# The reads times the decay on GpSimd instead of VectorE, and the first update ahead of the low-rank exponentials

### Which function is being tuned?

```python
p = proj + (token_shift(proj) - proj) * mu            # r | k | v | w_down | a_down
decay = exp(-exp(w_log));  a = sigmoid(a0 + ad @ a_lora_up)
kk = normalize(k * k_k);   k = k * (1 + (a - 1) * k_a)
# per head, state S (64 x 64), for each of 4096 tokens:
S_t = S_{t-1} diag(w_t) + (S_{t-1} a_t) b_t^T + v_t k_t^T     # a_t = -kk, b_t = kk * a
y_t = S_t r_t
# then group norm, r*k bonus, gate, output projection, residual, final RMSNorm
```

### Which lines change?

GpSimd's head and ScalarE's order.

GpSimd's `head`, which prepares the next block, gets two products more behind its decayed new keys: the reads times the decay, one for each half of the heads. They wait for the outputs of the block in work (`y_ps`), which read `LA`, and for the second exponential. VectorE no longer forms them. The Gram products wait for `read_ready` beside `lhs_ready`. In ScalarE's `run`, `take_u(0)` goes ahead of both halves of the low-rank exponentials.

```diff
-DVE_OWN = 14
+DVE_OWN = 12
...
-            head_pool = signal("head_pool", 1)
+            head_pool = signal("head_pool", 2)
+            read_ready = signal("read_ready", 1)
...
                     s.wait(lhs_ready, 1)
+                    s.wait(read_ready, 1)
...
                     if ahead:
                         take_group(n + 1, 2)
+                    take_u(0)
                     if ahead:
                         exp_low_rank(0)
-                    take_u(0)
-                    if ahead:
                         exp_low_rank(1)
...
-                def head(n):
+                def head(n, first=False):
...
+                    if not first:
+                        s.wait(y_ps, NC)
+                    hd.wait(exps_ready, 2)
+                    for e in range(2):
+                        h = half(e)
+                        hd(nc.gpsimd.tensor_tensor(LA[e][h, :, :, 1], chunks(mix[h, 0:4]), chunks(sig[h, 0]), ALU.mult),
+                           read_ready if e else head_pool)
                     hd.end("pool head")
...
-                head(0)
+                head(0, True)
...
-                    s.wait(exps_ready, 2)
-                    for e in range(2):
-                        h = half(e)
-                        s(nc.vector.tensor_tensor(LA[e][h, :, :, 1], chunks(mix[h, 0:4]), chunks(sig[h, 0]), ALU.mult), hold=False)
```

### What did one profiled run look like?

How to read it: one execution, slowest core, us unless ns; L and a number is a source line. 1 busy time by engine, 2 the same in 40 slices (tenths; PEclk the granted TensorE clock), 3 DMA queues, 4 the chain that set the end, 5 groups by cost and what they waited for, 6 DMA issues and landing times.

```text
span 2626.6 us, 74898 instructions
## 1 busy us (share of the span) xinstructions
PE 2547.5 (97%) x30741; PEld 2102.5 (80%) x30741; DVE 1520.5 (58%) x3199; ACT 1163.3 (44%) x2626; POOL 484.0 (18%) x622
## 2 busy tenths in 40 slices
PE   6999999999999999999999999999999999999995
PEld 6777777777778888888888888888888888888883
DVE  2412121212157677777767777776677777667774
ACT  3324242323225455544445554454455445445542
POOL 3210101010121112211211121121112112111210
PEclk8999999999999999999999999999999999999997
DMA  8632322323210001000000101000010100001000
GB/s 338 255 112 81 110 93 99 102 90 112 81 65 10 26 29 39 26 34 26 26 26 26 42 26 34 26 26 26 26 42 26 34 26 26 26 26 42 26 18 25
DMA packets 68706, 153.08 MB, mean 58 GB/s; under 512 B 3977, under 2 KB 37342, under 8 KB 66398
## 3 DMA queue, kind: packets, MB, share of 16 engines
q1 hardware_dynamic: 63134, 130.08, 14.1%
q0 software_dynamic: 1680, 11.01, 1.0%
q10 hardware_dynamic: 3632, 7.87, 0.8%
HBM read 98.61 MB, written 50.33 MB: 57 GB/s over the span
## 4 chain that ended last, share of the span: by engine, by line
PE 74%; DVE 16%; ACT 4%; issue 3%; DMA 1%; DVEq 0%; SPq 0%; ACTq 0%
PE banks L949 20%; PE banks L355 16%; PE banks L984 9%; PE banks L387 8%; PE banks L932 7%; PE banks L1004 6%; DVE SM L1587 2%; DVE LA L1570 2%; DVE LA L1576 2%; PE banks L960 1%; PE banks L1112 1%; DVE t L1467 1%; DVE mix L1438 1%; DVE kk L1474 1%; DVE stmp L1519 1%
## 5 line engine op out<-in xcount | busy, mean ns | idle before, releaser
L949 PE MATMUL banks<-xT,w 128*128 128x128 f32 x5232 | 634.0, 279 | 0.0
L949 PEld LDWEIGHTS banks<-xT,w 128*128 128x128 f32 x5232 | 598.3, 192 | 31.1 <-issue 27.1
L1255 ACT ACTIVATE LX<-banks 128x512 f32<-128x512 f32 (+1 forms) x384 | 184.9, 524 | 642.6 <-DVE WT L1532 436.5
L355 PE MATMUL banks<-xT,w 128*128 128x256 f32 x2048 | 448.3, 381 | 4.8 <-ACT xT L475 4.8
L355 PEld LDWEIGHTS banks<-xT,w 128*128 128x128 f32 x2048 | 391.3, 191 | 65.3 <-issue 10.5
L932 PE MATMUL banks<-xT,w 128*64 128x128 f32 x6944 | 420.1, 274 | 0.0
L932 PEld LDWEIGHTS banks<-xT,w 128*64 128x64 f32 x6944 | 380.3, 137 | 6.3
L984 PE MATMUL banks<-wo,Y 128*128 128x512 f32 x512 | 234.3, 601 | 4.7 <-DVE Y L1492 4.7
L387 PE MATMUL banks<-wo,yc 128*128 128x512 f32 x512 | 224.8, 592 | 0.0
L672 DVE TENSOR_SCALAR gate<-gate 128x1024 f32<-128x1024 f32 x16 | 11.1, 694 | 367.7 <-ACT gate L495 367.7
L1532 DVE TENSOR_TENSOR WT<-banks,level_mask 128x256 f32<-128x256 f32 x256 | 102.6, 422 | 187.7 <-PE banks L1004 179.7
(11 more groups left out here) (185 smaller groups left out, 3587.6 us busy)
## 6 DMA issues: line engine op xcount, KB each, us to landing
x_in<-in_x SPq DMA_DIRECT2D x16, 1024.0 KB, 7.4
xr<-in_x SPq DMA_DIRECT2D x32, 512.0 KB, 4.3
xt_dram<-xT SPq DMA_DIRECT2D x32, 512.0 KB, 8.6
h_dram<-xr SPq DMA_DIRECT2D x32, 512.0 KB, 2.6
xT<-xt_dram SPq DMA_DIRECT2D x32, 512.0 KB, 3.3
gate_row<-h_dram SPq DMA_DIRECT2D x32, 512.0 KB, 4.3
out<-gate_row SPq DMA_DIRECT2D x32, 512.0 KB, 2.6
w<-in_w_in POOLq DMA_DIRECT2D x8, 1088.0 KB, 10.9
```

What stands on the lines that cost most here:

```text
L355: last = nc.tensor.matmul(bank[t // 2][:, (t % 2) * T1:(t % 2 + 1) * T1], w1[:, k, t * P:(t + 1) * P], xT[:, k, :], start=(k == 0), stop=( ...
L949: last = (by_halves if halves else nc.tensor.matmul)(bank[b][:, q * P:(q + 1) * P], w2[:, k, (t0 + q) * P:(t0 + q + 1) * P], xT[par][:, k, :],
L1255: s(nc.scalar.activation(to, of, ACT.Copy), lx_ready, hold=False)
```

### How long did it take before?

| what | value |
|---|---|
| median of 3 runs | 2629.35 us (2628.88 to 2630.71) |
| profiled execution, its own time | 2628.31 us |
| its span in the trace | 2626.6 us |
| TensorE matmul busy | 2547.5 us, 97% |
| VectorE busy | 1520.5 us, 58% |
| ScalarE busy | 1163.3 us, 44% |
| GpSimd busy | 484.0 us, 18% |
| granted TensorE clock, mean | 0.988 |
| chain that ended last, by engine | PE 74%, DVE 16%, ACT 4%, issue 3%, DMA 1% |

### What happened to the run time?

The kernel needs nearly the same time, 0.20% more.

The changed kernel takes 2633.57 us (median of 20 runs, 2632.36 to 2635.78), the kernel before 2628.62 us (20 runs, 2626.83 to 2630.71): ratio 1.0020, 95% interval 1.0013 to 1.0027. The prediction was 2614 us.

The account below looks back on a forecast made before the run. The prediction took TensorE, nearly never idle in each of the second pass's 32 blocks, to bound the kernel. 2629.35 - 10 (Gram products) - 6 (first update) = 2613, taken as 2614 us, range 2606 to 2624.

Parts of the forecast that it names:

- What the change adds stays off the path.: Ahead of the Gram products: GpSimd's two added products end near 1519.7, 2 us before the Gram products could start.
- TensorE waits 10.6 us for the decayed keys, so about 10 us can come back.: Gram products, line 1112: without VectorE's reads the decayed keys come 1.4 us earlier, but only about 10 us comes back.
- The update ahead of the exponentials gives 6 us.: First update, ahead of line 1058: out about 0.8 us sooner, so 0.2 us a block, 6 us, is gone.
- The way to the other side: GpSimd's products and VectorE's replaced keys stretch each other; Gram products wait 0.7 us longer; about 2645 us; slower 0.07.

### Why was the prediction wrong?

**The main cause.** GpSimd's two new products run at the same time as VectorE's scaled replaced keys (`t`) and their decay (`BK`), whose two inputs lie in SBUF as GpSimd's do, and VectorE stands still meanwhile: its instructions end 0.55 us behind the end of a GpSimd product. The first instruction goes from 0.72 to 1.65 us on average, the pair behind it from 1.37 to 2.28 us: 1.83 us a block added to VectorE, where taking the reads away saved 1.37 us. The decayed keys that TensorE's Gram products (the products of keys and reads with decayed keys, early in each block) wait for come later, not sooner, and that wait grows from 10.6 to 20.7 us. Moved alone, the reads made the kernel 11.7 us slower (2641.05 against 2629.32 us). With the same products formed by GpSimd for nobody, and VectorE still forming its own, it took 2712.19 us, some 55 us of it from the standstill and some 25 from a lower clock behind the longer waits; with fills that only write, in the products' place, VectorE's two instructions kept 0.69 and 1.40 us and the kernel took 2633.15 against 2629.11 us. The Trainium skill, "SBUF — State Buffer", section "Who interferes with whom", says that a VectorE instruction with two SBUF inputs contends with a GpSimd instruction that reads SBUF, and not with one that only writes it; the traces agree, 1.64 us beside the products and 0.69 us beside the fills.

**"What the change adds stays off the path."** This step failed: the added products cost VectorE 1.83 us a block on the path. It asked only when GpSimd's result would be ready, about 2 us ahead of need, and that was right: the reads were done 2.8 us before the Gram products began, and nothing waited for them. It did not ask what VectorE would be doing while GpSimd read, and assumed VectorE's durations as they were.

**"TensorE waits 10.6 us for the decayed keys, so about 10 us can come back."** Too small. With the reads formed by no engine the kernel took 2595.20 us, 26.3 us less than with VectorE forming them and all else alike. In the block looked at, the Gram products started 0.52 us after the start of the transposes ahead of them instead of 1.02, and the first step of the inverse came another 0.13 us sooner; the wait row showed 0.31 us. A row of idle time counts only what no matmul covers, and here the Gram products began 0.20 us before the transposes had ended. The prediction also left out a second wait for VectorE, at the first step of the inverse, which the kernel before has in about every other block (`W` is that step's input):

```profile
PE banks L1004 <- DVE W L1544: 13.1, 17, 5.8
```

Without the reads it is 7.7 us in 3 waits. The price list is thus: 2595.2 us without the reads, 26.3 us for them on VectorE, 38.4 us on GpSimd (2633.6).

**"The update ahead of the exponentials gives 6 us."** Right, and a little small: ScalarE's new order alone gave 7.8 us (2621.51 against 2629.32 us), with the idle time ahead of the products behind the update down from 10.4 us in 32 waits to 2.3 us in 2, where the prediction had left about 0.1 us a block standing. It hides part of the loss: -7.8 and +11.7 make +3.9 us, where the whole change gave +5.0 us.

**The way to the other side** was named as GpSimd's and VectorE's instructions stretching each other so that the reads arrive last, at 2645 us. The stretching was found on VectorE; but the reads did not arrive last. Its time was 11 us too high, since it had VectorE's keys ready early and the Gram products waiting 0.7 us longer, where they waited 0.33 us longer (20.7 - 10.6 us over 31 blocks).

**What the profile before had shown.** The kernel before has the same collision in its first block, where GpSimd's decayed new keys run late (timeline, kernel before):

```profile
769.48 3.40 POOL L1375 TENSOR_TENSOR BK<-k,egi 64x512 f32<-64x512 f32 x2 [2.04 <-ACT egx L1227]
...
771.79 1.64 DVE L1475 SCALAR_TENSOR_TENSOR t<-kk,sig 128x512 f32<-128x512 f32 x1
```

That is the instruction that lasts 0.69 us in the fills' trace and 1.66 us in the changed kernel. In the blocks after the first, GpSimd was done before it began. The same view shows a clamp of 128x512 at 1.27 us beside a GpSimd product, and the same clamp at 0.43 us later in the block:

```profile
1504.15 1.04 POOL L1368 TENSOR_TENSOR rn<-kk 128x512 f32<-128x512 f32 x1 [20.42 <-DVE kk L1451]
...
1504.20 1.27 DVE L1456 TENSOR_SCALAR sig<-sig 128x512 f32<-128x512 f32 x1
...
1507.42 0.43 DVE L1456 TENSOR_SCALAR sig<-sig 128x512 f32<-128x512 f32 x1
```

The clamp has one tensor input, in SBUF. No run took GpSimd's product away beside it, so that GpSimd held it is read from this trace and not tested.

### What carries over to other kernels?

Before work goes from VectorE to GpSimd, lay GpSimd's new stretch over VectorE's timeline, and expect a standstill of whatever VectorE instruction has both inputs in SBUF there; here 1.37 us saved cost 1.83 us. Look first for instructions of one form with two durations in the profile before (0.69 and 1.64 us): the GpSimd work beside the long ones is the suspect. Do not take the idle time of TensorE ahead of one wait for all that taking away its cause can give: the row had 10 us, 26 us were measured, as matmuls overlapped and a second wait hung on the same engine.

### What did the runs show of the hardware?

- The standstill is recorded inside VectorE's instruction and not as idle time before it: 1.66 us at line 1483 with no wait shown ahead of it.
- VectorE instructions with one input in PSUM were not held: beside GpSimd's decayed new keys (1516.08 to 1519.07 in the changed kernel) the state sums took 0.88 us for two and the token shift 1.13 us for four, as they did at other times without GpSimd (0.88 and 1.13 us earlier in the same block).
- GpSimd's fills of 64x512 took 0.52 us each, its products of that size 1.57 us on average; VectorE's products of the same size took 0.69 us.
- With GpSimd's products added and read by nobody, TensorE waited 2.1 us ahead of the Gram products in each block. Behind that wait the granted clock fell in 19 of 31 blocks (0.73 in a stretch of 5 us) and stayed at 1.00 in the others; blocks with a fall took 60.7 us, those without 59.4.
